# Dilated attention: tokens by residue, v stationary, projections by pairs of heads between the units

## The chip, the cores and the metric

One core of a Trainium2 chip runs the whole program. The metric is the device time of one launch in microseconds (us), as a median of several runs.

## What is computed

The reference is a chain of blocks on x of 256 tokens by 1024 features, all in fp32: a first block of two layers (attention, short convolution, gated linear attention, and a mixture that gathers rows of two large tables), and a second block with four SwiGLU stages, one retention stage and one dilated attention stage. The change is in the dilated stage. Cut to what matters, for 3 groups with dilation 1, 4 and 16, 16 heads of 64 features:

```python
proj = (h @ w_in).reshape(B, S, N_GROUPS, 3, H_A, DH_A)      # 1024 -> 9216: q, k, v of 3 groups
for g, (window, dilation) in enumerate(DILATED_GROUPS):      # keys at a multiple of the dilation only,
    o, lse = dilated_group(q, k, v, bias_g, dilation, radius)  # at most 64 steps away
wts = jax.nn.softmax(jnp.stack(lses, axis=0), axis=0)
o = jnp.einsum('gbsh,gbshd->bshd', wts, jnp.stack(outs, axis=0))
return o.reshape(B, S, D_A) @ w_out
```

The bias depends on the distance of key and query (32 buckets, a table per group and head). Weighting the groups' softmaxes by their sums is the same as one softmax over the keys of all three groups.

## The kernel before

The engines have one instruction stream each and wait for each other by semaphores. The dilated stage stands between two SwiGLU stages. Its steps:

1. **Norm and turn.** `natural_to_hT` turns the normalised x by 16 transposes on TensorE into hT (features on partitions, 256 tokens along the row); `hT_banks` copies it out of PSUM. Bias rows: three matmuls with a one-hot table (L866) make the bias by distance for 16 heads; GpSimd's queue stores them in device memory (L2069) and loads the windows of the first two heads (L2072).
2. **Projections, all of them.** Three turns (one a group) of six chunks of weights, 1024 rows by 512 columns, 2 MB each. Four chunks give q and k turned (`chunk_transposed`, L479: weights stationary, hT moving, 256 columns), two give v (`chunk_natural`, L460: hT stationary, 512 columns moving). ScalarE and VectorE copy the banks out in turn (L1907, L1910 and L1476, L1479). SyncE's queue loads the chunks into two slots of `w` by turns (`fill`, L2140); a slot is given back by `release` at the first matmul of the chunk after.
3. **The loop over 32 units**, a unit being one head and 128 queries. `scores` (L886): three matmuls, one a group, 64 rows deep, all 256 keys moving. VectorE scales and adds the bias window (L1491, 768 columns), takes the maximum (L1495) and negates it (L1497). ScalarE takes the exponential with its sum (L1915). TensorE turns the six 128x128 blocks (`transpose_into`, L493), ScalarE and VectorE copy them to pT2 (L1920, L1505), and six matmuls with pT2 stationary and v moving, 64 columns (L905), give the unit's output, which VectorE divides by the sum into o2 (L1512). The scores run two units ahead. ScalarE's queue loads the bias window of the head after next (`load_bias`, L1894), 384 values a partition and group.
4. **Output.** `natural_to_hT(o2)` turns the outputs, and two chunks of the output matrix follow (L460, 64 matmul instructions), then the norm of the result (L1670 and after).

Every fp32 matmul is two MATMUL instructions in the trace, each with its weight load; a transpose is one.

## Time and profile before

| | |
|---|---|
| median of 3 runs | 3673.68 us (3665.81 to 3679.16) |
| profiled execution | 3668.74 us |
| its span | 3666.9 us |
| TensorE busy | 3223.9 us, 88% of the span |
| VectorE, ScalarE, GpSimd busy | 1344.4, 577.6, 1238.1 us |
| chain that ended last | TensorE 57%, issue 12%, GpSimd 12%, DMA 10%, VectorE 7% |
| lines of the loop, busy | L886 90.6 us, L905 90.2 us, L493 53.1 us |

The span is one execution seen by the profiler. A page of the profile gives busy time by engine and by line; PEclk is the share of TensorE's full clock (2.4 GHz) that was granted, so that 0.50 is 1.2 GHz. A line can be a helper's that several stages call: L479 and L460 are also the retention stage's.

### The profile page before, as it was taken

To read this page: it belongs to the slowest core of one execution; us is meant where nothing else is said; L and a number is where in the kernel's file an instruction comes from. 1 tells how busy PE (TensorE), PEld (TensorE's weight loads), DVE (VectorE), ACT (ScalarE), POOL (GpSimd) and SP (SyncE) were. 2 spreads that over 40 slices of the span, in tenths; PEclk is the share of its full clock that TensorE was granted. 3 is DMA by queue.
4 is the path that set the end of the run, shared out by engine and by line. 5 is a ranking of instruction groups with operands and counts; after the bars stand their busy time and mean duration, and the time that the engine had idled before them with its cause. 6 is when DMAs were issued, how large, how long until landed. Compare 5 with 4: busy or idle time off the path is not lost.

```text
span 3666.9 us, 30357 instructions
## 1 busy us (share of the span) xinstructions
PE 3223.9 (88%) x10810; PEld 1887.8 (51%) x10810; DVE 1344.4 (37%) x3227; ACT 577.6 (16%) x1359; POOL 1238.1 (34%) x1110
## 2 busy tenths in 40 slices
PE   7678987998888888676899899999898998996898
PEld 4334432443434433222477677786676777443676
DVE  4475756666466755655200100342101001204100
ACT  3122221222222221111100000121000001012000
POOL 1275776867677776777300000000000000200000
PEclk9788999999998999999999899656999999998999
DMA  6699999999999999999644334111454444441452
GB/s 208 243 354 345 398 404 406 362 375 382 404 406 363 397 388 404 348 365 353 239 137 159 131 140 160 56 40 66 150 170 136 150 138 151 145 130 64 142 168 95
DMA packets 361377, 886.80 MB, mean 242 GB/s; under 512 B 28763, under 2 KB 125051, under 8 KB 361132
## 3 DMA queue, kind: packets, MB, share of 16 engines
q0 software_dynamic: 150976, 550.54, 39.1%
q1 hardware_dynamic: 201600, 326.22, 26.0%
q10 hardware_dynamic: 8684, 8.54, 0.7%
q8 instruction: 65, 1.06, 0.1%
q14 instruction: 52, 0.43, 0.0%
HBM read 884.07 MB, written 1.15 MB: 241 GB/s over the span
## 4 chain that ended last, share of the span: by engine, by line
PE 57%; issue 12%; POOL 12%; DMA 10%; DVE 7%; ACT 1%; another core or an unknown queue 1%; POOLq 0%; DVEq 0%; SPq 0%; ACTq 0%
PE pb L820 13%; PE pb L797 9%; PE pb L460 9%; DMA arena<-in_peer_v,arena 7%; PE pb L835 6%; PE pb L479 6%; POOL arena L2040 6%; POOL arena L2049 5%; PE pb L544 5%; PE pb L905 2%; PE pb L886 2%; DMA arena<-in_peer_u,arena 2%; DVE arena L1405 1%; PE pb L600 1%; PE pb L493 1%
## 5 line engine op out<-in xcount | busy, mean ns | idle before, releaser
L797 PE MATMUL pb<-arena,hT 128*128 128x512 f32 x2048 | 1001.9, 625 | 199.8 <-DMA arena<-in_peer_v,arena 145.6
L1405 DVE CUSTOM_DVE_ANT_0 arena<-arena,xn 128x1024 f32<-128x1024 f32 x512 | 626.7, 1234 | 431.0 <-DMA arena<-in_peer_u,arena 400.8
L797 PEld LDWEIGHTS pb<-arena,hT 128*128 128x128 f32 x2048 | 382.0, 197 | 748.5 <-issue 673.8
L2049 POOL DMA_INDIRECT arena<-in_peer_v,arena x512 | 571.9, 1117 | 256.2 <-issue 126.8
L2040 POOL DMA_INDIRECT arena<-in_peer_u,arena x512 | 573.0, 1119 | 231.0 <-issue 147.6
L820 PE MATMUL pb<-hT,arena 128*128 128x256 f32 x2816 | 616.6, 380 | 3.3 <-ACT hT L1656 3.3
L2001 POOL TENSOR_TENSOR st<-st,mhalf 128x2 f32<-128x2 f32 (+2 forms) x33 | 27.6, 837 | 1685.6 <-DVE st L1043 1526.4
L820 PEld LDWEIGHTS pb<-hT,arena 128*128 128x128 f32 x2816 | 536.1, 191 | 93.1 <-issue 17.2
L544 PE MATMUL pb<-arena,hT 128*128 128x512 f32 x768 | 359.4, 613 | 12.8 <-issue 5.0
L1453 DVE TENSOR_TENSOR arena<-arena,pb 128x256 f32<-128x256 f32 x88 | 37.1, 421 | 824.7 <-ACT arena L1882 824.7
L835 PE MATMUL pb<-arena 128*128 128x512 f32 x704 | 308.6, 592 | 0.0
L460 PE MATMUL pb<-arena,hT 128*128 128x512 f32 x704 | 305.1, 595 | 1.7 <-ACT xn L1656 0.8
L544 PEld LDWEIGHTS pb<-arena,hT 128*128 128x128 f32 x768 | 148.3, 197 | 197.3 <-issue 184.4
L479 PE MATMUL pb<-hT,arena 128*128 128x256 f32 x1024 | 223.2, 381 | 0.8 <-ACT hT L1656 0.8
L460 PEld LDWEIGHTS pb<-arena,hT 128*128 128x128 f32 x704 | 134.3, 191 | 169.1 <-issue 166.6
L835 PEld LDWEIGHTS pb<-arena 128*128 128x128 f32 x704 | 133.8, 190 | 151.3 <-issue 149.3
L479 PEld LDWEIGHTS pb<-hT,arena 128*128 128x128 f32 x1024 | 195.4, 191 | 30.3 <-issue 2.6
L1854 ACT ACTIVATE hT<-tab,arena 128x128 f32<-128x128 f32 x512 | 172.1, 390 | 213.1 <-DVE arena L1418 77.7
L1882 ACT ACTIVATE arena<-pb 128x256 f32<-128x256 f32 x88 | 33.7, 383 | 824.2 <-PE pb L820 824.2
L905 PEld LDWEIGHTS pb<-arena 128*128 128x128 f32 x384 | 84.3, 329 | 21.4 <-issue 19.5
L886 PE MATMUL pb<-arena 64*128 64x256 f32 x192 | 90.6, 641 | 1.0 <-DVE arena L1479 1.0
L905 PE MATMUL pb<-arena 128*128 128x64 f32 x384 | 90.2, 425 | 1.1 <-ACT arena L1920 1.1
(279 smaller groups left out, 1871.5 us busy)
## 6 DMA issues: line engine op xcount, KB each, us to landing
arena<-in_w_in SPq DMA_DIRECT2D x48, 1024.0 KB
arena<-in_ffn_w_gate SPq DMA_DIRECT2D x44, 1024.0 KB, 7.2
arena<-in_ffn_w_up SPq DMA_DIRECT2D x44, 1024.0 KB, 9.6
arena<-in_ffn_w_down SPq DMA_DIRECT2D x44, 1024.0 KB, 5.1
arena<-in_attn_w_in SPq DMA_DIRECT2D x18, 2048.0 KB, 7.9
arena<-in_peer_w_q SPq DMA_DIRECT2D x32, 1024.0 KB
arena<-in_ret_w_in SPq DMA_DIRECT2D x16, 2048.0 KB, 9.0
arena<-in_w_out SPq DMA_DIRECT2D x16, 1024.0 KB
```

The lines of the kernel that those rows point to most:

```text
L460: ins = nc.tensor.matmul(o, src[:, k, t * P:(t + 1) * P], wk[:, k, :], start=first and k == 0, stop=last and k == KD - 1)
L479: ins = nc.tensor.matmul(o[:, 0:SEQ], wk[:, k, m * P:(m + 1) * P], hT[:, k, :], start=k == 0, stop=k == KD - 1)
L544: ins = nc.tensor.matmul(o, h1[:, part * (KD // 2) + k, :], wk[:, k, :], start=part == first and k == 0, stop=part != first and k == KD // ...
L797: ins = nc.tensor.matmul(pb[:, 2 * t + half, :], diag[:, n % DIAGS, :], vrow[:, n % RING, half * CH:(half + 1) * CH], start=n % PICKS == 0 ...
L820: ins = nc.tensor.matmul(o[:, g * SEQ:(g + 1) * SEQ], wk[:, g, k, m * P:(m + 1) * P], hT[:, k, :], start=k == 0, stop=k == KD - 1)
L835: ins = nc.tensor.matmul(pb[:, 2 * t + half, :], ffh[:, s, m, t * P:(t + 1) * P], wd[:, s, m, half * CH:(half + 1) * CH], start=j == 0 and ...
L886: ins = nc.tensor.matmul(o, qT2[r, g * KD + h // 2, t * P:(t + 1) * P], kT2[r, g * KD + h // 2, :], start=True, stop=True)
L905: ins = nc.tensor.matmul(o[:, 0:ADH], pT2[:, j, :], v2[:, kt, g * D + h * ADH:g * D + (h + 1) * ADH], start=j == 0, stop=j == 5)
L1405: V.tensor_tensor_reduce(out=row, in0=row, in1=xn[:, n // PICKS % NT, :], scale=1.0, scalar=0.0, op0=ALU.mult, op1=ALU.add, accum_out=hdot ...
L1854: A.activation(diag[:, n % DIAGS, :], ident, ACT.Copy, scale=wgt[:, u % 4, k:k + 1]).then_inc(diag_ready, 1)
L2040: G.indirect_dma_start(out=urow[:, n % RING, :], out_offset=None, in_=table_u, in_offset=bass.IndirectOffsetOnAxis(ap=eid[:, u % 4, k:k + ...
L2049: G.indirect_dma_start(out=vrow[:, n % RING, :], out_offset=None, in_=table_v, in_offset=bass.IndirectOffsetOnAxis(ap=eid[:, u % 4, k:k + ...
```

## The change

- **Tokens by residue modulo 4.** hT is copied out of the banks with its tokens in the order of their residue modulo 4 (`by_residue`, `from_tokens`). For dilation 4 and 16 a query has keys only among the tokens of its own residue, so 128 queries (two residues) take 128 keys there. A unit has 512 key columns instead of 768, four blocks to turn instead of six, four matmuls with v instead of six. The outputs go back into the order of tokens in VectorE's copy to oT (`outputs`).
- **Normalised probabilities.** VectorE multiplies the probabilities by the reciprocal of their sum before they are turned (`normalised`).
- **v stationary.** `weighted` has v stationary (128 x 64) and pT2 moving (128 columns); the output comes out turned, four units into one bank, so no `natural_to_hT(o2)` is left: oT is what the output projection needs.
- **Projections by pairs of heads.** The weights come as 128 columns each (one pair of heads of q, k or v of one group): nine DMAs of 512 KB a pair, four into slot 0 and five into slot 1 (which reaches into the space of the SwiGLU's down weights, so the first of these waits for the end of the SwiGLU). A pair's projections are four steps (`projections`): three, then three matmul groups of 256 columns, then two groups of 384 columns. Pair 0's stand ahead of the loop; those of pair p + 1 lie one step in each of pair p's four units.
- **Bias.** The rows are cut into 12 blocks of 64 a head; SyncE's queue loads four windows a pair (64 partitions x 12 x 64 values), behind the weights.
- `natural_to_hT` gives back the last weight slot at its first transpose (in all stages).

```diff
-bias = part(2, NG, HANK)
-ssc = part(3, NG, SEQ)
-pT2 = part(NG * NT, P)
-o2 = part(NT, D)
-onehot = o2.rearrange("p t n -> p (t n)")[:, 0:NG * TOEPW]
-buckets = pT2.rearrange("p j q -> p (j q)")[:, 0:NG * AH]
+bias = part(4, WINDOW * STEPS)
+ssc = part(3, KEYS)
+pT2 = part(KEYS)
+oT = part(KD, SEQ)
+onehot = part(ROWW)
+buckets = part(NG * AH)
+wqk = arena[:, SLOT:SLOT + 2 * KD * P].rearrange("p (m k n) -> p m k n", m=2, k=KD)
+wv = arena[:, SLOT + 2 * KD * P:SLOT + 5 * KD * P].rearrange("p (g k n) -> p g k n", g=NG, k=KD)
...
+def window(h, rh):
+    return bass.AP(tensor=scratch.tensor, offset=h * ROWW + rh * P, ap=[[1, STEPS], [P, WINDOW], [1, STEPS]])
...
                 j = b % 2 * NT + t
                 ins = nc.tensor.transpose(banks[b // 2][:, j * P:(j + 1) * P], src[:, t, b * P:(b + 1) * P], ident)
+                if t == 0 and b == 0:
+                    release(ins)
...
+        slot[0] = 0
...
-        with turns(pe, NG, {given[0]: 10, given[1]: 10, filledw[0]: 48, filledw[1]: 48}):
-            for _ in range(4):
-                chunk_transposed()
-            for _ in range(2):
-                chunk_natural(hT, (0, 1))
-        pe.wait_ge(took[0], given[0].at() + 2)
-        pe.wait_ge(took[1], given[1].at() + 2)
-        units = [(h, t) for h in range(AH) for t in range(NT)]
+        def keys_queries(ms, wk, last):
+            for m in ms:
+                e = m % 2
...
+                    ins = nc.tensor.matmul(o, wk[:, m, k, :], hT[:, k, :], start=k == 0, stop=k == KD - 1)
+                    if k == 0:
+                        release(ins)
+                ins.then_inc(filled[e], 1)
+            if last is not None:
+                spent[0] = last
...
+            for k in range(KD):
+                ins = nc.tensor.matmul(o, hT[:, k, t * P:(t + 1) * P], wv[:, :, k, :], start=k == 0, stop=k == KD - 1)
...
+        def projections(step):
+            if step == 0:
+                pe.wait_ge(w_ready[0], filledw[0].add(64))
+                keys_queries((0, 1, 2), wa, None)
+            elif step == 1:
+                keys_queries((3,), wa, 0)
+                pe.wait_ge(w_ready[1], filledw[1].add(80))
+                keys_queries((0, 1), wqk, None)
+                marks.append((given[0].n, given[1].n))
+            else:
+                values(step - 2)
+                if step == 3:
+                    spent[0] = 1
+                    marks.append((given[0].n, given[1].n))
...
-                o = pflat[:, (u % 2) * D + g * SEQ:(u % 2) * D + (g + 1) * SEQ]
-                ins = nc.tensor.matmul(o, qT2[r, g * KD + h // 2, t * P:(t + 1) * P],
-                                       kT2[r, g * KD + h // 2, :], start=True, stop=True)
+            if u % 4 == 0:
+                for e in range(2):
+                    pe.wait_ge(took[e], marks[u // 2][e] + 2)
+            for g, cols, keys in ((0, slice(0, SEQ), slice(0, SEQ)), (1, slice(SEQ, SEQ + P), slice(t * P, (t + 1) * P)),
+                                  (2, slice(SEQ + P, KEYS), slice(t * P, (t + 1) * P))):
+                ins = nc.tensor.matmul(pb[:, u % 2, cols], qT2[r, g * KD + h // 2, t * P:(t + 1) * P],
+                                       kT2[r, g * KD + h // 2, keys], start=True, stop=True)
             ins.then_inc(pe_dve, sums.one())
+        def weighted(u):
+            h, t = divmod(u, NT)
+            pair = u // 4
+            if u % 4 == 0:
+                for e in range(2):
+                    pe.wait_ge(took[e], marks[2 * pair + 1][e] + 2)
+                if pair >= 2:
+                    pe.wait_ge(outs_taken, pair - 1)
+            pe.wait_ge(took[0], turned[u] + 2)
+            o = pb[(h % 2) * ADH:(h % 2 + 1) * ADH, 2 + pair % 2, t * P:(t + 1) * P]
+            for j, (g, kt) in enumerate(((0, 0), (0, 1), (1, t), (2, t))):
+                ins = nc.tensor.matmul(o, v2[:, kt, g * D + h * ADH:g * D + (h + 1) * ADH],
+                                       pT2[:, j * P:(j + 1) * P], start=j == 0, stop=j == 3)
+            if u % 4 == 3:
+                ins.then_inc(outs_summed, 1)
+        turned = []
+        for step in range(4):
+            projections(step)
         scores(0)
         scores(1)
-        for u, (h, t) in enumerate(units):
-            pe.wait_ge(act_pe, from_act.add(1))
-            flat = ssc[:, u % 3, :, :].rearrange("p g k -> p (g k)")
-            transpose_into(0, [flat[:, j * P:(j + 1) * P] for j in range(4)])
-            transpose_into(1, [flat[:, j * P:(j + 1) * P] for j in range(4, 6)])
-            if u + 2 < len(units):
+        for u in range(AH * NT):
+            pe.wait_ge(dve_pe, from_dve.add(1))
+            transpose_into(0, [ssc[:, u % 3, j * P:(j + 1) * P] for j in range(4)])
+            turned.append(given[0].n)
+            if u // 4 + 1 < PAIRS:
+                projections(u % 4)
+            if u + 2 < AH * NT:
                 scores(u + 2)
-            pe.wait_ge(took[0], given[0].at() + 2)
-            pe.wait_ge(took[1], given[1].at() + 2)
-            pe.wait_ge(took[1], given[1].add(1))
-            o = ring(1)
-            for j in range(6):
-                g, kt = j // 2, j % 2
-                ins = nc.tensor.matmul(o[:, 0:ADH], pT2[:, j, :],
-                                       v2[:, kt, g * D + h * ADH:g * D + (h + 1) * ADH],
-                                       start=j == 0, stop=j == 5)
-            ins.then_inc(filled[1], 1)
-        natural_to_hT(o2)
+            weighted(u)
+        pe.wait_ge(scores_read, AH * NT)
         for c in range(2):
-            ins = chunk_natural(hT, None, banks=(c, 2 + c))
...
+                    if c == 0 and t == 0 and k >= KD - 2:
+                        pe.wait_ge(outs_taken, k + 1)
+                    ins = nc.tensor.matmul(pb[:, c + 2 * t, :], oT[:, k, t * P:(t + 1) * P], wk[:, k, :],
+                                           start=k == 0, stop=k == KD - 1)
+                    if t == 0 and k == 0:
+                        release(ins)
...
-        dve.wait_ge(bias_first, 32)
+        def normalised(u):
+            r = st[:, 28 + u % 3:29 + u % 3]
+            dve.wait_ge(act_dve, from_act.add(1))
+            V.reciprocal(r, st[:, 24 + u % 3:25 + u % 3]).then_inc(own_dve, own.one())
+            dve.wait_ge(own_dve, own.at())
+            V.tensor_scalar(ssc[:, u % 3], ssc[:, u % 3], r, None, ALU.mult).then_inc(dve_pe, 1)
...
+            dve.wait_ge(outs_summed, pair + 1)
...
         scores(1)
-        for u, (h, t) in enumerate(units):
...
+        normalised(0)
+        for u in range(AH * NT):
+            if u + 1 < AH * NT:
+                normalised(u + 1)
+            if u % 4 == 0 and u:
+                outputs(u // 4 - 1)
+            if u // 4 + 1 < PAIRS:
+                projections(u // 4 + 1, u % 4)
+            if u + 2 < AH * NT:
                 scores(u + 2)
-            dve.wait_ge(own_dve, own.at())
-            dve.wait_ge(filled[1], got.add(1))
-            V.tensor_scalar(o2[:, t, h * ADH:(h + 1) * ADH], bank()[:, 0:ADH], r, None, ALU.mult).then_inc(took[1], 1)
-        dve.wait_ge(took[1], got.at() + 2)
-        told().then_inc(dve_pe, NT)
-        hT_banks()
+        outputs(PAIRS - 1)
...
-        hT_banks(hT)
-        with turns(act, NG, {got: 10}) as g:
...
+        for c in (0, 2):
+            act.wait_ge(filled[0], got.add(1))
+            A.activation(by_residue(hT[:, 2 * c:2 * c + 2, :]), from_tokens(bank()), ACT.Copy).then_inc(took[0], 1)
...
+        exponentials(0)
+        exponentials(1)
         for u in range(AH * NT):
-            h, t = divmod(u, NT)
...
-            if t == 0 and 0 < h < AH - 1:
-                load_bias(h + 1)
-            act.wait_ge(filled[0], got.add(1))
-            A.activation(pT2[:, 0:4, :], bank().rearrange("p (j q) -> p j q", j=4), ACT.Copy).then_inc(took[0], 1)
-        hT_banks(hT)
+            taken(pT2[:], wide(KEYS))
+            if u // 4 + 1 < PAIRS:
+                projections(u // 4 + 1, u % 4)
+            if u + 2 < AH * NT:
+                exponentials(u + 2)
...
-        pool.dma_start(scratch, xnflat[0:AH, 0:NG * TOEPW]).then_inc(toep_stored, 16)
-        pool.wait_ge(toep_stored, 16)
-        for h in range(2):
-            pool.dma_start(bias[:, h, :, :], window(h)).then_inc(bias_first, 16)
+        pool.dma_start(scratch[:, 0:NBLOCK * P], xnflat[0:AH, 0:NBLOCK * P]).then_inc(toep_stored, 16)
...
-        with turns(sp, NG, {fills[0]: 3, fills[1]: 3}) as g:
-            for c in range(6):
-                fill(chunk(a["attn_w_in_2"][0], g * 3 * D + c * CH))
...
+        def refill(s, srcs, dsts):
+            sp.wait_ge(w_free[s], fills[s].add(1))
+            for src, dst in zip(srcs, dsts):
+                sp.dma_start(dst, src).then_inc(w_ready[s], 16)
...
+        def biases(pair):
+            if pair >= 2:
+                sp.wait_ge(scores_read, 4 * (pair - 1))
+            for h in (2 * pair, 2 * pair + 1):
+                for rh in range(2):
+                    sp.dma_start(bias[rh * STEPS:(rh + 1) * STEPS, h % 4, :].rearrange("p (b c) -> p b c", b=WINDOW),
+                                 window(h, rh)).then_inc(bias_ready[pair % 2], 16)
+        for pair in range(PAIRS):
+            c = slice(pair * P, (pair + 1) * P)
+            refill(0, [win[:, g, m, :, c] for g in range(2) for m in range(2)], [wa[:, m] for m in range(4)])
+            if pair == 0:
+                sp.wait_ge(pe_dve, mark["sums"][posts[0] - 1])
+            refill(1, [win[:, 2, m, :, c] for m in range(2)] + [win[:, g, 2, :, c] for g in range(NG)],
+                   [wqk[:, m] for m in range(2)] + [wv[:, g] for g in range(NG)])
+            if pair == 0:
+                sp.wait_ge(toep_stored, 16)
+                biases(0)
+            if pair + 1 < PAIRS:
+                biases(pair + 1)
```

TensorE, the loop before, from the end of the projections (L886 scores, L493 turning, L905 weighting; one turn of the loop is three rows):

```order
L460 MATMUL pb<-arena,hT 128x512 x8
L142 REGISTER_ALU
L142 COMPARE_AND_BRANCH
L886 MATMUL pb<-arena 128x256 x6
L493 MATMUL pb<-tab,arena 128x128 x6
L886 MATMUL pb<-arena 128x256 x3
L905 MATMUL pb<-arena 128x64 x6
L493 MATMUL pb<-tab,arena 128x128 x6
L886 MATMUL pb<-arena 128x256 x3
L905 MATMUL pb<-arena 128x64 x6
```

TensorE with the change, from the end of pair 0's projections (L938 scores, L506 turning, L893 q and k, L905 values, L953 weighting):

```order
L905 MATMUL pb<-arena,hT 128x384 x16
L938 MATMUL pb<-arena 128x256
L938 MATMUL pb<-arena 128x128 x2
L938 MATMUL pb<-arena 128x256
L938 MATMUL pb<-arena 128x128 x2
L506 MATMUL pb<-tab,arena 128x128 x4
L893 MATMUL pb<-hT,arena 128x256 x24
L938 MATMUL pb<-arena 128x256
L938 MATMUL pb<-arena 128x128 x2
L953 MATMUL pb<-arena 64x128 x4
L506 MATMUL pb<-tab,arena 128x128 x4
L893 MATMUL pb<-hT,arena 128x256 x24
```

Each turning is now followed by 24 (in two of four units) or by 8 wide projection matmuls, of 256 or of 384 columns, and then by the narrow scores and weighting. The last four units have none between.

SyncE's queue with the change, from the last SwiGLU piece through the first pairs:

```order
L2300 DMA arena<-in_ffn_w_down 128x2x1024
L150 REGISTER_ALU
L150 COMPARE_AND_BRANCH
L2316 DMA arena<-in_attn_w_in 128x8x128 x9
L2325 DMA arena<-bias_rows 64x12x64 x8
L2316 DMA arena<-in_attn_w_in 128x8x128 x9
L2325 DMA arena<-bias_rows 64x12x64 x4
L2316 DMA arena<-in_attn_w_in 128x8x128 x9
L2325 DMA arena<-bias_rows 64x12x64 x4
```

The bias windows of the pair after next stand ahead of that pair's weights, on the same queue.

## Rows read from the trace of the kernel before

**Rows 1.** Dilated stage, windows: us, busy PE, PEld, DVE, ACT, POOL; PEclk, DMA, GB/s.

```profile
2058.20:2309.00 250.80, 249.86 (x961) 183.34 (x960) 15.02 (x31) 14.06 (x31) 2.08 (x3) 0.99 0.44 156
2309.00:2530.90 221.90, 217.86 (x769) 175.68 (x769) 91.03 (x193) 48.44 (x96) 0.00 (x0) 0.51 0.11 38
2530.90:2535.40 4.50, 3.67 (x17) 3.30 (x17) 1.38 (x2) 1.20 (x2) 0.00 (x0) 0.50 0.00 0
2535.40:2564.90 29.50, 29.46 (x64) 12.69 (x64) 0.00 (x0) 0.01 (x1) 0.00 (x0) 0.94 0.42 143
```

**Rows 2.** Timeline, TensorE, one unit of the loop and the start of the next.

```profile
2332.04 2.82 PE L905 MATMUL pb<-arena 128*128 128x64 f32 x12
2334.66 1.49 PE L493 MATMUL pb<-tab,arena 128*128 128x128 f32 x6
2336.07 2.93 PE L886 MATMUL pb<-arena 64*128 64x256 f32 x6
```

**Rows 3.** Timeline, ScalarE, copies out of the projections' banks.

```profile
2135.88 0.60 ACT L1910 ACTIVATE arena<-pb 128x512 f32 x1 [13.12 <-PE pb L460]
...
2173.84 0.38 ACT L1907 ACTIVATE arena<-pb 128x256 f32 x1 [6.51 <-PE pb L479]
```

**Rows 4.** Timeline, TensorE, narrow matmuls at the full clock.

```profile
2309.05 2.83 PE L886 MATMUL pb<-arena 64*128 64x256 f32 x12 [0.98 <-DVE arena L1479]
...
566.70 1.05 PE L768 MATMUL pb<-arena 128*128 128x128 f32 x8
...
478.08 1.04 PE L557 MATMUL pb<-tab,xn 128*128 128x128 f32 x8
```

**Rows 5.** Timeline, from the last projection into the loop.

```profile
2310.69 0.96 DVE L1491 SCALAR_TENSOR_TENSOR arena<-pb,arena 128x768 f32<-128x768 f32 x1 [1.79 <-PE pb L886]
2311.68 0.95 DVE L1495 TENSOR_REDUCE st<-arena 128x1 f32<-128x768 f32 x1
...
2312.86 0.93 ACT L1915 ACTIVATE arena<-arena,st 128x768 f32<-128x768 f32 x1 [9.64 <-DVE st L1497]
...
2313.94 1.54 PE L493 MATMUL pb<-tab,arena 128*128 128x128 f32 x6 [2.07 <-ACT arena L1915]
```

**Rows 6.** Windows, a gap in an earlier stage, and the start of the output projection.

```profile
466.00:470.00 4.00, 1.92 (x4) 0.61 (x4) 1.23 (x2) 0.00 (x0) 3.31 (x3) 1.00 1.04 400
470.00:474.00 4.00, 3.68 (x5) 1.32 (x6) 1.23 (x2) 0.00 (x0) 3.16 (x3) 0.57 1.03 407
474.00:478.00 4.00, 3.49 (x8) 1.28 (x8) 1.74 (x2) 0.00 (x0) 3.37 (x5) 1.00 1.03 410
2535.40:2539.00 3.60, 3.60 (x5) 1.53 (x6) 0.00 (x0) 0.00 (x0) 0.00 (x0) 0.50 0.04 11
```

**Rows 7.** Timeline, the start of the stage on TensorE and SyncE's queue.

```profile
2011.14 270.85 SPq L2140 DMA_DIRECT2D arena<-in_attn_w_in  x18
...
2048.55 3.65 PE L506 MATMUL pb<-tab,xn 128*128 128x128 f32 x16 [10.90 <-DVE xn L1014]
...
2058.23 17.00 PE L479 MATMUL pb<-hT,arena 128*128 128x256 f32 x71
2059.62 15.07 SPq L2140 DMA_DIRECT2D arena<-in_attn_w_in  x2
```

**Rows 8.** DMA: the page's issues, size each, us to landing.

```profile
arena<-in_attn_w_in SPq DMA_DIRECT2D x18, 2048.0 KB, 7.9
```

**Rows 9.** DMA queue in 2100 to 2300 us: packets, MB, share of 16 engines.

```profile
q1 hardware_dynamic: 15147, 30.56, 43.7%
```

**Rows 10.** DMA in 20 to 28 us: packets by size, then the queue.

```profile
DMA packets 3267, 0.85 MB, mean 106 GB/s; under 512 B 2641, under 2 KB 3169, under 8 KB 3267
q1 hardware_dynamic: 3267, 0.85, 47.2%
```

**Rows 11.** Groups by line, TensorE weight loads of 128 and of 32 columns.

```profile
L600 PEld LDWEIGHTS pb<-arena 128*32 128x32 f32 x1024 | 45.8, 132 | 31.0 <-issue 29.9 <-DVE cells L993 0.8
...
L590 PEld LDWEIGHTS pb<-arena 128*128 128x128 f32 x48 | 7.6, 200 | 16.3 <-issue 10.3 <-ACT arena L1682 6.0
```

161 lines of the change are left out of this document (102 added, 59 removed).

## The prediction

> **What bounds the stage now.** I read the windows of the stage first. From the first projection to the norm of the result it takes 250.8 + 221.9 + 4.5 + 29.5 = 506.7 us [rows 1]. TensorE is busy in all but some 6 us of it, so VectorE and ScalarE (91 and 48 us busy in the loop) set nothing, and only TensorE's own work counts. The two long parts differ in one thing: the projections run at a granted clock of 0.99, the loop at 0.51 [rows 1]. The timeline of a unit shows 2.82 + 1.49 + 2.93 us of matmuls back to back [rows 2], 6.9 us a unit, and the clock does not come back although there is no gap. So the loop pays twice: for 768 columns of scores where two groups need only a third or less of them, and for the half clock.
>
> **Projections.** The same columns are multiplied. A group of eight matmuls of 256 columns took half of 0.38 + 6.51 us (a bank for each reader), 3.45 us; two groups of 512 columns took 0.60 + 13.12 us [rows 3], so one of 384 takes 6.86 x 3/4 = 5.15 us. A pair has six and two: 31.0 us; eight pairs 248 us. That is what the three turns took, less the wait behind the last copy.
>
> **A unit in the loop, at the full clock.** Twelve score instructions of 256 columns took 2.83 us, 0.22 each without the drain; eight of 128 columns took 1.05 us and eight transposes 1.04 us, 0.125 each [rows 4]. New scores: 2 x 0.22 + 4 x 0.125 = 0.94; turning 4 x 0.125 = 0.5; weighting 8 x 0.125 = 1.0. With seams 2.5 us. Units 0 to 27 have a projection step between: 28 x 2.5 = 70 us. Weighting with v stationary is not in the trace; the bounds are the 0.107 us in which 128 columns move at the rate of the projections (13.72 us for 32 instructions of 512) and the 0.125 us of the rows, and I take the upper, since a weight load hides badly behind 128 columns.
>
> TensorE: Matmul & The Clock Gate (step 1 of "Step-by-step" in Part 2) of the Trainium skill says that a weight load's time scales with the stationary operand's columns, so 64 columns should load faster; by that the weighting is 8 x 0.107 us a unit and the sum 4 to 5 us less. The trace agrees in direction: 132 ns for 32 columns, 200 ns for 128 [rows 11].
>
> What lies behind this on the other engines is covered. VectorE's scaling of 768 columns took 0.96 us and its maximum 0.95 [rows 5]; for 512 columns that is 0.64 each, with two reciprocals or negations of 0.15 and a new multiply of at most 0.64: 2.3 us, and up to 0.9 us of projection copies, against the 7.6 us of the shortest such unit. If that cover is gone (the last four units) it is close to TensorE's own time. The copies with tokens in another order cost at most a few tenths, once.
>
> **Start of the loop.** Before, the first two scores took 2.8 us and TensorE then sat 2.07 us for the first exponential [rows 5]. Now the first scores take 1.9 us, and the chain has more links: VectorE's part of unit 0 (1.6 us), then of unit 1 ahead of the reciprocal and the multiply of unit 0, with the exponential beside it. From the first score to the first transpose 5.9 us, so TensorE idles 4.0. The clock will fall there, as it did in a gap of 2.4 us elsewhere (0.57 in the four us after it); half clock lasted 3.6 us when wide matmuls followed [rows 6]: 1.7 us lost. Sum 7.6 us.
>
> **The last four units** have nothing between. I take the half clock: turning 1.0 (four of six in 1.49), scores 1.96 (a third of 2.93, and four instructions at 0.25), weighting 1.9 (eight of twelve in 2.82) [rows 2]: 4.85 us. Two units have scores; the last two have none and wait 1.0 us for the copy to pT2: 3.9 us. Together 17.5, less 1.1 before the clock falls: 16.4 us.
>
> **End.** The turning of o2 goes, 4.5 us [rows 1]. The last outputs are copied while the output projection's first six blocks run; 0.5 us, and 29.5 us as before, the slow first microseconds included.
>
> **Start of the stage, and the queue.** Before, the first chunk was fetched at 2011, long ahead [rows 7]; now slot 0 can only be refilled after the first transpose (2048.6), and the old release reached the queue 1.4 us later (2058.23 to 2059.62) [rows 7]. So nine DMAs start at 2050. What do runs of 512 B cost? 2 KB packets took 0.437 x 200 us x 16 / 15147 = 92 ns of an engine [rows 9]; packets of 260 B on average 0.472 x 8 x 16 / 3267 = 18.5 ns [rows 10]. A line between them gives 29 ns for 512 B. Of a 2 MB chunk's 7.9 us to landing [rows 8] 64 x 92 ns = 5.9 are packets, so 2.0 us are fixed. Slot 0, 4096 packets: 256 x 29 ns = 7.4 + 2.0, landed at 2060, where TensorE would be ready at 2058.5: I take 2 us (0 to 5).
>
> Later refills have deadlines. Slot 0 is given back in a pair's second step, but its refill stands behind the next bias windows, which wait for the scores of that unit. From those scores to the next pair's first step TensorE has 1.0 us of weighting, two units of 5.15 + 2.5 and a turning of 0.5, 16.9 us with seams; the chain is 1.0 us for VectorE, 1.4 us of queue, 192 x 18.5 ns = 3.6 us of windows, 7.4 us and 2.0: 15.4 us. Slot 1 is given back at the first step and wanted one such step, a unit's narrow part and one group later (10.35 + 2.5 + 3.45), after 16.3 us; 320 x 29 ns + 2.0 + 1.4 = 12.7 us. Both just fit; TensorE waits for neither, cost nothing, by 1.5 and 3.6 us.
>
> DMA: Bandwidth & Descriptors ("Specifications") of the Trainium skill speaks against this change: below 512 B a transfer is a read-modify-write, so the windows' 256 B runs would be no cheaper than 512 B ones. By that the windows take 2 us more a pair, and six pairs wait some 0.5 us, 3 us on the sum. Rows 10 do not bear out a higher price than 18.5 ns.
>
> **Sum.** 2 + 248 + 7.6 + 70 + 16.4 + 30 = 374 us in place of 506.7: 133 us less. The profiled execution took 3668.7 us, 5 us below the median; I take the 133 from the median: 3541 us. Best case: clock up at the end (-6), no gap to speak of at the start (-5), cheaper weighting (-5), weights in time (-2): 3523. A measurement here can tell some 0.3%, 11 us, from no change.
>
> **Rivals.**
> 1. *The clock dips in each narrow stretch.* Scores, weighting and turning follow each other for 2.5 us between wide matmuls. For: the loop before held 0.51 while 217.9 of 221.9 us were busy [rows 1], so such matmuls count little, and a gap of 2.4 us was enough for a fall [rows 6]. Against: these are not gaps, and 5 to 10 us of wide matmuls follow. Price: 3.5 us at half clock, 1.75 us, in 28 units: 49 us, 3590 us. Chance 0.2; with dips in some units only, in between.
> 2. *Weights late.* If a 512 B packet costs half of a 2 KB one, 46 ns, slot 0's chain is 19.8 us (2.9 late) and slot 1's 18.1 (1.8 late): 4.7 us for six pairs, 28 us, 3569; if the windows' packets cost as much, 60 us in all, 3601. For: shorter runs, two deadlines with little room. Against: rows 10. Chance 0.15.
> 3. *The slow side: packets cost by their number.* A pair has 9216 + 3072 packets, 768 an engine. At the 92 ns of a 2 KB packet they take 71 us, where TensorE needs 31 + 10 = 41: seven pairs at 30 us more, 208 us, 3749 us. It decides from 60 us a pair, 78 ns a packet. Rows 10 speak against it plainly. Chance 0.03.
> 4. *No gain worth the name*, because waits between the engines that I count as covered are in the path of every unit: 133 / 28, so 4.7 us a unit. VectorE now stands between exponential and turning, but it has a whole unit's time. Chance 0.02.
>
> **How the numbers follow.** Forecast 0.6 (3523 to 3560), rivals 0.2, 0.15, 0.03, 0.02. The range from 3522 to 3600 leaves out the third and fourth, the far end of the second, and what I have not thought of. Faster 0.95, same 0.02, slower 0.03.
>
> **What would show it.** From the first wide matmul to the end of the output projection some 374 us; granted clock near 1.00 in the units with projections and 0.5 in the last four; TensorE idle some 4 us once, after the first scores; 31.0 + 10.0 us a pair; queue share in the stage near 0.5, with no wait of TensorE for attn_w_in after the first. Wrong would be: PEclk under 0.9 through the loop (rival 1), a wait for the weights at each first or second step (2, 3), a TensorE idle before each turning (4), or weighting at more than 0.13 us an instruction.

## The result, and the profile after

The changed kernel takes 3539.45 us (median of 8 runs, 3531.58 to 3545.56), the kernel before 3672.45 us (8 runs, 3663.24 to 3679.16): ratio 0.9636, 95% interval 0.9619 to 0.9653. Forecast: 3541 us.

The profiled execution took 3536.82 us, its span is 3534.8 us: 132.1 us less than before. From the first transpose of this stage to the first of the next it took 394.8 us in place of 527.0. So the whole difference lies in the stage; in what follows "the stage" is this stretch.

Windows of the changed kernel: the first four microseconds of pair 0's projections and their rest; the start of the loop in two pieces; the 28 units with projections; the last four units; the output projection. Columns as in [rows 1], to which they answer.

```profile
2057.00:2061.00 4.00, 4.00 (x10) 3.15 (x11) 0.00 (x0) 0.00 (x0) 0.53 (x1) 0.50 1.01 276
2061.00:2089.00 28.00, 28.00 (x115) 22.07 (x114) 1.27 (x3) 2.92 (x5) 0.00 (x0) 0.98 0.71 172
2091.50:2095.50 4.00, 1.26 (x10) 1.01 (x8) 3.19 (x10) 0.91 (x3) 0.00 (x0) 1.00 0.00 0
2095.50:2099.50 4.00, 3.48 (x11) 2.94 (x12) 1.12 (x3) 1.32 (x3) 0.00 (x0) 0.60 0.08 20
2100.00:2389.90 289.90, 289.90 (x1389) 225.47 (x1387) 77.40 (x199) 46.47 (x109) 0.00 (x0) 1.00 0.53 130
2389.90:2402.40 12.50, 8.87 (x62) 6.86 (x61) 6.23 (x17) 4.48 (x10) 0.00 (x0) 1.00 0.00 0
2402.40:2430.10 27.70, 27.70 (x65) 12.06 (x64) 0.62 (x1) 0.00 (x0) 0.00 (x0) 1.00 0.46 152
```

TensorE is busy in all 289.9 us of the long part, at the full clock, where the loop before stood at 0.51. The half clock appears twice, for some four microseconds each: in pair 0's projections and at the start of the loop. The first is a remainder: TensorE had stood at 0.50 since the stage's first transpose at 2046 us. So it had in the kernel before, where the windows read 0.50 up to 2060 us and 0.72 from 2060 to 2062, some 3 us into the projections.

The timeline of TensorE from the wait for the first weights, then over the loop's start and its first units, and the last units:

```profile
2046.07 3.65 PE L519 MATMUL pb<-tab,xn 128*128 128x128 f32 x16 [10.91 <-DVE xn L1088]
...
2056.98 5.39 PE L893 MATMUL pb<-hT,arena 128*128 128x256 f32 x12 [0.73 <-DMA arena<-in_attn_w_in]
...
2090.74 2.02 PE L938 MATMUL pb<-arena 64*128 64x256 f32 x12
2096.02 0.94 PE L506 MATMUL pb<-tab,arena 128*128 128x128 f32 x4 [3.26 <-DVE arena L1597]
2096.75 11.97 PE L893 MATMUL pb<-hT,arena 128*128 128x256 f32 x48
2108.66 1.14 PE L938 MATMUL pb<-arena 64*128 64x256 f32 x6
2109.73 1.09 PE L953 MATMUL pb<-arena 128*64 128x128 f32 x8
2110.74 0.66 PE L506 MATMUL pb<-tab,arena 128*128 128x128 f32 x4
2111.24 10.53 PE L893 MATMUL pb<-hT,arena 128*128 128x256 f32 x48
...
2395.80 1.09 PE L953 MATMUL pb<-arena 128*64 128x128 f32 x8 [0.84 <-ACT arena L1793]
...
2399.00 1.09 PE L953 MATMUL pb<-arena 128*64 128x128 f32 x8 [1.53 <-ACT arena L1793]
...
2402.38 4.13 PE L981 MATMUL pb<-arena 128*128 128x512 f32 x9
```

From 2108.66 to 2111.24 a unit's narrow part takes 2.58 us (scores 1.07, weighting 1.01, turning 0.50), against 2.82 + 1.49 + 2.93 us before [rows 2]. No idle time stands at any of these lines. The groups of L893 and L953 over the whole span, and DMA in 2052 to 2380 us (queue, then issues), answer to [rows 11], [rows 8] and [rows 9]:

```profile
L893 PE MATMUL pb<-hT,arena 128*128 128x256 f32 x768 | 172.3, 385 | 0.7 <-DMA arena<-in_attn_w_in 0.7
L893 PEld LDWEIGHTS pb<-hT,arena 128*128 128x128 f32 x768 | 147.6, 194 | 22.3 <-DMA arena<-in_attn_w_in 2.1
...
L953 PEld LDWEIGHTS pb<-arena 128*64 128x64 f32 x256 | 27.1, 136 | 7.9 <-ACT arena L1793 4.5
```

```profile
q1 hardware_dynamic: 98630, 44.94, 56.1%
...
arena<-in_attn_w_in SPq DMA_DIRECT2D x68, 512.0 KB, 7.1
```

0.7 us is all that TensorE waited for weights (2.1 us by its weight loads), and it is the first wait. A packet took 0.561 x 328 us x 16 / 98630 = 29.8 ns of an engine.

### The profile page after: what moved, and what is told of

It is laid out like the page before. It is cut to its first block, busy times and chain, and to the rows that moved or that the text cites. A ratio compares the mean times of both kernels' runs of the same rounds, so it can differ in the third digit from the quotient of the medians.

```text
span 3534.8 us, 29890 instructions
## 1 busy us (share of the span) xinstructions
PE 3091.0 (87%) x10668; PEld 1789.7 (51%) x10668; DVE 1330.3 (38%) x3235; ACT 569.9 (16%) x1359; POOL 1256.1 (36%) x1108
## 4 chain that ended last, share of the span: by engine, by line
PE 57%; POOL 13%; issue 13%; DMA 7%; DVE 7%; ACT 2%; another core or an unknown queue 1%; SPq 0%; POOLq 0%; DVEq 0%; ACTq 0%
PE pb L835 13%; PE pb L812 11%; PE pb L850 6%; POOL arena L2157 6%; PE pb L473 6%; POOL arena L2166 6%; PE pb L559 6%; PE pb L893 5%; DMA arena<-in_peer_v,arena 4%; DMA arena<-in_peer_u,arena 2%; PE pb L905 2%; PE pb L492 2%; PE pb L615 1%; PE pb L938 1%; DVE arena L1486 1%
## 5 line engine op out<-in xcount | busy, mean ns | idle before, releaser
L812 PE MATMUL pb<-arena,hT 128*128 128x512 f32 x2048 | 995.0, 621 | 200.0 <-DMA arena<-in_peer_v,arena 134.0
L812 PEld LDWEIGHTS pb<-arena,hT 128*128 128x128 f32 x2048 | 379.0, 196 | 744.2 <-issue 682.8
L2166 POOL DMA_INDIRECT arena<-in_peer_v,arena x512 | 579.2, 1131 | 254.1 <-issue 125.5
L2157 POOL DMA_INDIRECT arena<-in_peer_u,arena x512 | 585.4, 1143 | 211.9 <-issue 152.6
L835 PE MATMUL pb<-hT,arena 128*128 128x256 f32 x2816 | 616.6, 380 | 3.3 <-ACT hT L1760 3.3
L835 PEld LDWEIGHTS pb<-hT,arena 128*128 128x128 f32 x2816 | 536.1, 191 | 93.0 <-issue 17.2
L559 PE MATMUL pb<-arena,hT 128*128 128x512 f32 x768 | 366.0, 622 | 24.0 <-issue 12.3
L559 PEld LDWEIGHTS pb<-arena,hT 128*128 128x128 f32 x768 | 149.9, 200 | 212.5 <-issue 194.9
L850 PEld LDWEIGHTS pb<-arena 128*128 128x128 f32 x704 | 133.8, 190 | 151.3 <-issue 149.2
L473 PE MATMUL pb<-arena,hT 128*128 128x512 f32 x448 | 192.7, 592 | 0.8 <-ACT xn L1760 0.8
L893 PE MATMUL pb<-hT,arena 128*128 128x256 f32 x768 | 172.3, 385 | 0.7 <-DMA arena<-in_attn_w_in 0.7
L893 PEld LDWEIGHTS pb<-hT,arena 128*128 128x128 f32 x768 | 147.6, 194 | 22.3 <-DMA arena<-in_attn_w_in 2.1
L1793 ACT ACTIVATE arena<-pb 128x512 f32<-128x512 f32 (+3 forms) x164 | 79.3, 483 | 474.2 <-PE pb L893 126.4
L473 PEld LDWEIGHTS pb<-arena,hT 128*128 128x128 f32 x448 | 85.0, 190 | 107.3 <-issue 106.2
L905 PE MATMUL pb<-arena,hT 128*128 128x384 f32 x256 | 85.0, 486 | 0.0
L519 PE MATMUL pb<-tab,xn 128*128 128x128 f32 x96 | 21.5, 417 | 64.3 <-DVE xn L1088 64.3
```

Source lines behind the costliest of these rows:

```text
L473: ins = nc.tensor.matmul(o, src[:, k, t * P:(t + 1) * P], wk[:, k, :], start=first and k == 0, stop=last and k == KD - 1)
L559: ins = nc.tensor.matmul(o, h1[:, part * (KD // 2) + k, :], wk[:, k, :], start=part == first and k == 0, stop=part != first and k == KD // ...
L812: ins = nc.tensor.matmul(pb[:, 2 * t + half, :], diag[:, n % DIAGS, :], vrow[:, n % RING, half * CH:(half + 1) * CH], start=n % PICKS == 0 ...
L835: ins = nc.tensor.matmul(o[:, g * SEQ:(g + 1) * SEQ], wk[:, g, k, m * P:(m + 1) * P], hT[:, k, :], start=k == 0, stop=k == KD - 1)
L850: ins = nc.tensor.matmul(pb[:, 2 * t + half, :], ffh[:, s, m, t * P:(t + 1) * P], wd[:, s, m, half * CH:(half + 1) * CH], start=j == 0 and ...
L893: ins = nc.tensor.matmul(o, wk[:, m, k, :], hT[:, k, :], start=k == 0, stop=k == KD - 1)
```

## The experiments

The 133 us can come from three places: the clock that the loop before had lost, the smaller units, and the strewing, by which is meant that the projections of the next pair lie one step in each unit and no longer all ahead of the loop. Units with nothing between them are called bare. The runs separate the three. Each is timed against the kernel before, beside it on the same chip. The edits are against the changed kernel, or where it is said against the kernel before.

### e2_gap_filled: the kernel before, with its gap filled

Against the kernel before. Six matmuls of 256 columns whose result nobody reads, between the first two scores and the first turning.

```diff
                 scores(1)
+                for n in range(6):
+                    nc.tensor.matmul(pb[:, 7, 0:SEQ], hT[:, n % KD, 0:P], hT[:, n % KD, :], start=True, stop=True)
                 for u, (h, t) in enumerate(units):
```

> The kernel before, with six extra matmuls of 256 columns (2.6 us) after the first two scores, where TensorE sat idle for 2.07 us; their result is never read. Theory A (the gap alone costs the clock): the loop runs at 1.00 and some 3.6 to 4 us a unit in place of 6.9, about 3575 us. Rival B (the old narrow form, 64 columns moving and loads of 128, is too light for the full clock): the clock falls within the first units and the time is that of before, 3672 us.

3554.97 us, ratio 0.9700 (0.9670 to 0.9730). The stage took 422.9 us, 104 us less than before. Timeline of TensorE and windows of the start and of the rest of the loop:

```profile
2300.52 2.83 PE L886 MATMUL pb<-arena 64*128 64x256 f32 x12 [0.98 <-DVE arena L1481]
2303.28 2.86 PE L893 MATMUL pb<-hT 128*128 128x256 f32 x12
2305.97 0.82 PE L493 MATMUL pb<-tab,arena 128*128 128x128 f32 x6
2306.72 1.56 PE L886 MATMUL pb<-arena 64*128 64x256 f32 x6
2308.21 1.55 PE L907 MATMUL pb<-arena 128*128 128x64 f32 x12
```

```profile
2300.50:2306.00 5.50, 5.48 (x25) 4.52 (x26) 3.73 (x5) 1.03 (x2) 0.00 (x0) 1.00 0.01 1
2306.00:2422.80 116.80, 114.77 (x769) 95.82 (x768) 82.33 (x189) 47.47 (x94) 0.00 (x0) 1.00 0.22 72
```

The same instructions as in [rows 2] now take 3.63 us a unit in place of 6.9, at a clock of 1.00 to the end of the loop; the turning of o2 and the output projection behind it ran at the full clock too, the latter in 27.7 us. So a gap of 2.07 us at the start of the loop [rows 5] had cost the kernel before the full clock for the 220 us that followed. Twelve extra instructions give back 104 of the change's 132 us.

### e5_burst_in_unit_8: the same loop at either level

Against the kernel before. Gap left as it is, twelve wide matmuls in unit 8 alone.

```diff
                     pe.wait_ge(took[1], given[1].at() + 2)
+                    if u == 8:
+                        for n in range(12):
+                            nc.tensor.matmul(pb[:, 4 + 2 * (given[0].n % 2), 0:SEQ], hT[:, n % KD, 0:P], hT[:, n % KD, :],
+                                             start=True, stop=True)
                     pe.wait_ge(took[1], given[1].add(1))
```

> The kernel before with its gap at the start of the loop left as it is, and twelve extra matmuls of 256 columns in the ninth unit (some 8 us, part of it at half clock); their result is never read. Theory A (the old narrow matmuls hold whichever level they find): units 0 to 8 at 6.9 us and clock 0.50, the 23 after the burst at 3.63 us and 1.00; 222 us become about 62 + 8 + 84 = 154, and the turning and the output projection gain 5: 73 us less, ratio 0.980. Rival B (the level reached at the start of the loop decides, or the old form is too light to keep what it is given in mid-loop): back at 0.50 within a few units, ratio 1.00 to 1.002.

3593.82 us, ratio 0.9811 (0.9775 to 0.9847); the stage took 456.3 us. Windows before, in and after the burst:

```profile
2310.00:2370.00 60.00, 59.42 (x204) 47.26 (x204) 24.68 (x53) 14.11 (x29) 0.00 (x0) 0.50 0.12 40
2370.00:2376.70 6.70, 6.70 (x25) 5.72 (x25) 2.06 (x3) 0.00 (x0) 0.00 (x0) 0.78 0.00 0
2376.70:2450.00 73.30, 73.30 (x487) 60.99 (x487) 52.22 (x118) 30.20 (x60) 0.00 (x0) 1.00 0.23 81
```

204 instructions in 60 us ahead of the burst, 487 in 73 us behind it, of the same kind and without a gap on either side. The old loop neither loses nor wins the clock; it keeps what it has. That fits e2, whose fill at the start held to the end.

### e10_gap_part: a third of the fill

Against the kernel before. As e2_gap_filled, with two matmuls in place of six.

```diff
-                for n in range(6):
+                for n in range(2):
```

> The kernel before with two extra matmuls of 256 columns (0.9 us) after the first two scores in place of six, so that TensorE still sits idle for 1.2 us. Theory (only the length of the idle stretch matters, and 1.2 us between busy stretches left the clock up in an earlier stage): clock 1.00 through the loop, ratio 0.970 as with six. Rival (any fall in this loop is kept for good, and 1.2 us of idle time is enough for one where the neighbours are narrow): ratio 1.00.

3566.4 us, ratio 0.9741 (0.9711 to 0.9771). In the profiled execution (3556.96 us) the stage took 423.8 us, and the clock did not fall. TensorE's timeline:

```profile
2296.30 2.83 PE L886 MATMUL pb<-arena 64*128 64x256 f32 x12 [0.98 <-DVE arena L1481]
2299.06 1.13 PE L893 MATMUL pb<-hT 128*128 128x256 f32 x4
2301.20 0.88 PE L493 MATMUL pb<-tab,arena 128*128 128x128 f32 x6 [1.01 <-ACT arena L1917]
```

An idle time of 1.01 us here, with one of 0.98 us ahead of the scores as before, did not cost the clock in that execution. Two of the four runs took 3572.66 and 3575.58 us, one 3560.14 us. Their mean granted clock over the whole span was 0.949 and 0.946, against 0.953 and 0.952 in the other two, so somewhere they stood at the half clock for longer; where, was not recorded. Executions of e3 (3588.92 us, 0.947) and e6 (3566.39 us, 0.948) stand out in the same way without such a part fill. So this run says that a part of the fill was enough once, not that it is safe. The expectation of 0.970, as with six, lies just outside the interval, and the interval overlaps that of e2.

### e9_wide_values: the old loop with wider weighting

Against the kernel before, gap left in. The weighting moves v of both heads of a pair, 128 columns, and the unit's 64 are taken from them.

```diff
-                        ins = nc.tensor.matmul(o[:, 0:ADH], pT2[:, j, :],
-                                               v2[:, kt, g * D + h * ADH:g * D + (h + 1) * ADH],
+                        ins = nc.tensor.matmul(o[:, 0:P], pT2[:, j, :],
+                                               v2[:, kt, g * D + h // 2 * P:g * D + (h // 2 + 1) * P],
...
-                    V.tensor_scalar(o2[:, t, h * ADH:(h + 1) * ADH], bank()[:, 0:ADH], r, None, ALU.mult).then_inc(took[1], 1)
+                    V.tensor_scalar(o2[:, t, h * ADH:(h + 1) * ADH], bank()[:, h % 2 * ADH:(h % 2 + 1) * ADH], r, None, ALU.mult).then_inc(took[1], 1)
```

> The kernel before, gap and all, with 128 columns of v moving in each weighting matmul in place of 64 (the other head's half of the result is not used). By the half-clock rates this costs 0 to 0.5 us a unit. Theory C (what lets the changed kernel's unstrewn loop climb back from 0.50 and not the old one is the weighting's form, 64 columns behind a load of 128 being mostly load): the clock comes back within some units and the loop then runs near 3.8 us a unit: ratio 0.97 to 0.975. Rival D (it is the whole unit, the scores and loads as well): the loop stays at 0.50, ratio 1.00 to 1.005.

3557.90 us, ratio 0.9704 (0.9680 to 0.9728); the profiled execution took 3570.26 us, its stage 431.6 us. Windows from the turning behind the gap:

```profile
2311.00:2326.50 15.50, 15.44 (x54) 12.41 (x54) 6.64 (x14) 3.33 (x8) 0.00 (x0) 0.50 0.11 39
2326.50:2340.00 13.50, 13.50 (x82) 11.06 (x82) 8.76 (x21) 5.74 (x12) 0.00 (x0) 0.95 0.16 58
2340.00:2421.90 81.90, 81.90 (x539) 68.39 (x538) 59.84 (x134) 33.23 (x66) 0.00 (x0) 1.00 0.25 84
```

The gap cost the clock as before, but after some 16 us it came back by itself and stayed, as theory C had it; a unit then took 3.65 us. The only difference from the kernel before is that the twelve weighting instructions of a unit move 128 columns instead of 64. They cost next to nothing at the full clock: a group took 1.60 us where e2's took 1.55. What the chip asks for before it gives the level back, this pair of kernels does not tell.

### e1_unstrewn: the new units without projections between

All eight pairs' projections ahead of the loop, as before; units, layout and weights as changed.

```diff
-                for step in range(4):
-                    projections(step)
+                for _ in range(PAIRS):
+                    for step in range(4):
+                        projections(step)
                 scores(0)
...
-                    if u // 4 + 1 < PAIRS:
-                        projections(u % 4)
```

VectorE's and ScalarE's streams are changed alike, and the bias windows follow the last weights.

> The changed kernel with all eight pairs' projections ahead of the loop, so that the 32 units follow each other without wide matmuls between. Theory A (the clock keeps the level it has: the narrow matmuls hold either, and the idle time of TensorE at the start of the loop pulls it down): granted clock 0.50 through the loop as in the kernel before, 4.85 us a unit, 155 us where the strewn kernel has 92: about 3600 us. Rival B (the new narrow form, 128 columns moving, holds or regains the full clock by itself, as the last four units of the changed kernel at 1.00 suggest): about 3.1 us a unit, 3545 to 3555 us.

3547.04 us, ratio 0.9694 (0.9663 to 0.9725). The stage took 414.7 us, 20 us more than with strewing, and not the 63 us more (155 against 92) of theory A, a loop at 0.50. Rival B holds, once the clock is back. Windows of the first scores and the gap, of what followed, and of the rest of the loop, then TensorE's timeline there and VectorE's for one unit:

```profile
2297.60:2303.30 5.70, 2.09 (x14) 1.76 (x13) 4.21 (x11) 1.48 (x4) 0.00 (x0) 0.80 0.01 1
2303.30:2314.00 10.70, 10.70 (x40) 8.41 (x40) 4.52 (x13) 2.98 (x8) 0.00 (x0) 0.50 0.02 5
2314.00:2411.90 97.90, 79.78 (x527) 62.72 (x525) 64.12 (x177) 37.50 (x86) 0.00 (x0) 1.00 0.34 70
```

```profile
2318.77 1.09 PE L953 MATMUL pb<-arena 128*64 128x128 f32 x8 [0.55 <-ACT arena L1791]
...
2322.07 1.06 PE L953 MATMUL pb<-arena 128*64 128x128 f32 x8 [0.56 <-ACT arena L1791]
```

```profile
2318.27 0.17 DVE L1594 RECIPROCAL st<-st 128x1 f32<-128x1 f32 x1 [0.88 <-ACT arena L2024]
2318.47 0.49 DVE L1596 TENSOR_SCALAR arena<-arena,st 128x512 f32<-128x512 f32 x1
2318.87 0.42 DVE L1576 SCALAR_TENSOR_TENSOR arena<-pb,arena 128x256 f32<-128x256 f32 x1
2319.20 0.41 DVE L1580 SCALAR_TENSOR_TENSOR arena<-pb,arena 128x256 f32<-128x256 f32 x1
2319.72 0.69 DVE L1586 TENSOR_REDUCE st<-arena 128x1 f32<-128x512 f32 x1
2320.44 0.15 DVE L1588 TENSOR_SCALAR st<-st 128x1 f32<-128x1 f32 x1
```

The new units bring the clock back after 10.7 us. Then TensorE is busy for only 79.8 of 97.9 us. From one weighting to the next it is 3.3 us, of which 0.55 is a wait for ScalarE's copy. The ring that sets this stands in VectorE's rows: reciprocal, multiply, the next unit's scaling in two parts, maximum, negation; then 0.88 us without work until ScalarE's exponential of that unit is through, 3.2 us in all. Bare, the smaller unit is bounded by that ring: 3.2 to 3.3 us, only 0.3 to 0.4 us shorter than the old unit at the full clock (3.63). Between projections the ring has 7.8 us or more (5.25 + 2.58), and TensorE's own 2.58 us is what counts.

### e6_unstrewn_filled: the same with its gap filled

As e1_unstrewn, with nine wide matmuls behind the first scores.

```diff
                 scores(1)
+                pe.wait_ge(took[0], given[0].at() + 2)
+                pe.wait_ge(took[1], given[1].at() + 2)
+                for n in range(9):
+                    nc.tensor.matmul(pb[:, 7, 0:SEQ], hT[:, n % KD, 0:P], hT[:, n % KD, :], start=True, stop=True)
```

> The changed kernel unstrewn, with nine extra matmuls of 256 columns (3.9 us) in the gap of 3.6 us at the start of its loop. Without them the clock was 0.50 for 10.7 us and the first units took 4.94 us in place of 3.28. Theory A: no fall, some 5 us less than unstrewn, ratio 0.968. Rival (the idle 0.5 to 0.9 us in each bare unit pull the clock down in time anyway): no gain, ratio 0.9694 or above.

3546.03 us, ratio 0.9706 (0.9667 to 0.9745). The stage took 410.2 us, 4.5 us less than e1's, and the clock stayed at 1.00; the timing alone, 0.9706 against 0.9694 with overlapping intervals, does not tell the two apart. By the profile theory A holds. The loop still takes 3.2 us a unit: the ring, not the clock, is what strewing hides.

### e3_six_blocks: strewn, but with the old number of narrow instructions

Each score, turning and weighting of the groups with dilation is done twice, so that a unit issues six blocks' work again on TensorE; the result is unchanged.

```diff
                                                kT2[r, g * KD + h // 2, keys], start=True, stop=True)
+                        if g:
+                            ins = nc.tensor.matmul(pb[:, u % 2, cols], qT2[r, g * KD + h // 2, t * P:(t + 1) * P],
+                                                   kT2[r, g * KD + h // 2, keys], start=True, stop=True)
...
+                    for n in (2, 3):
+                        nc.tensor.matmul(o, v2[:, t, n * D + h * ADH - D:n * D + (h + 1) * ADH - D],
+                                         pT2[:, n * P:(n + 1) * P], start=True, stop=True)
...
-                    transpose_into(0, [ssc[:, u % 3, j * P:(j + 1) * P] for j in range(4)])
+                    transpose_into(0, [ssc[:, u % 3, j * P:(j + 1) * P] for j in (2, 3, 0, 1, 2, 3)], (2, 3, 0, 1, 2, 3))
```

> The changed kernel with TensorE's narrow work of 768 columns in each unit: the scores, turnings and weightings of groups 1 and 2 are issued twice (each first result is overwritten). By the rates measured in the changed kernel (0.157 us a score instruction, 0.125 a turning, 0.127 a weighting) a unit gets 4 x 0.157 + 2 x 0.125 + 4 x 0.127 = 1.39 us longer, 44 us in all: 3584 us, granted clock 1.00 between the projections. Rival (the narrow stretch, now 4.0 us long, makes the clock dip in each unit): another 1.7 us a unit, near 3635 us.

3564.28 us, ratio 0.9756 (0.9712 to 0.9800); the stage took 428.2 us in its profiled execution, 33 us more than the changed kernel, at a clock of 1.00 from 2100 to 2390 us. One unit of it, from its scores to the next projections:

```profile
2189.62 0.92 PE L938 MATMUL pb<-arena 64*128 64x256 f32 x4
2190.38 0.38 PE L941 MATMUL pb<-arena 64*128 64x128 f32 x2
2190.60 0.38 PE L938 MATMUL pb<-arena 64*128 64x128 f32 x2
...
2193.30 10.53 PE L893 MATMUL pb<-hT,arena 128*128 128x256 f32 x48
```

The narrow part takes 3.68 us, 1.10 more than the 2.58 of the changed kernel, for ten added instructions: 0.11 us each. The expectation had 1.39, from rates between 0.125 and 0.157, and so 44 us in all; 28 times 1.10 is 31 us, and the rest of the 33 stands at the loop's two ends. The ratio is 0.0120 above that of the changed kernel, 44 us. But one execution of the four stands apart (3588.92 us, mean clock 0.947), and by the medians it is 3564.28 - 0.9636 x 3662.05 = 35.5 us. So the smaller unit is worth some 33 us once TensorE alone sets the pace. In e1 against e2 it was worth 8 us, and 13 with the gap of e1 filled (e6), since there the ring took over. Part of these is the turning of o2, which only the old kernel has (2.9 us in e2, from 2421.53 to 2424.47).

One comparison more: strewn with six blocks' work the stage takes 428.2 us, not less than the old kernel with its gap filled (e2, 422.9), though 2.8 us of it are an idle time at the loop's start that e2 does not have. Strewing by itself gained nothing here; its 20 us exist because the smaller unit, bare, waits for the ring.

### e4_half_runs: weights in runs of 256 bytes

Every weight DMA is cut in two halves of 64 columns: the same bytes in twice the packets.

```diff
-                        sp.dma_start(dst, src).then_inc(w_ready[s], 16)
+                        for e in (slice(0, ADH), slice(ADH, P)):
+                            sp.dma_start(dst[:, :, e], src[:, :, e]).then_inc(w_ready[s], 16)
```

The waits for the weights count 128 and 160 instead of 64 and 80.

> The changed kernel with each weight DMA cut into two of 64 columns, so runs of 256 B and twice the packets. Theory (a packet costs by its bytes, 18.5 ns for 256 B): a pair's weights take 21 us of an engine in place of 17, slot 0 late by at most 2 us a pair: 3540 to 3555 us. Rival (a packet of 256 B costs as much as one of 512 B, 29 ns): both slots late by some 6 us in each pair, about 3620 us.

3528.65 us, ratio 0.9628 (0.9599 to 0.9658), the stage 397.1 us: not slower than the changed kernel, so that neither the rival's delay came nor the small one of the theory. DMA in 2045 to 2380 us:

```profile
q1 hardware_dynamic: 172735, 45.35, 76.6%
```

A packet took 0.766 x 335 us x 16 / 172735 = 23.8 ns, more than the 18.5 ns of [rows 10]. Even with 172735 packets the queue keeps up; TensorE waits 3.2 us for weights in all, 2.3 of them at the start. Taking 23.8 ns for the changed kernel's 24,576 packets of windows (eight pairs of 3072), its other packets, nearly all of 512 B, come out at (98630 x 29.8 - 24576 x 23.8) / 74054 = 31.8 ns, an estimate.

### e7_shifted and e8_changed_again: the start of the loop

e7_shifted puts the next pair's first step ahead of the first turning, where TensorE idled, and every later step one unit earlier (the streams of the other engines alike); e8_changed_again is the changed kernel itself, timed beside it.

```diff
                 scores(1)
+                projections(0)
...
-                    if u // 4 + 1 < PAIRS:
-                        projections(u % 4)
+                    if (u + 1) // 4 + 1 < PAIRS:
+                        projections((u + 1) % 4)
```

> The changed kernel with every strewn step one unit earlier, so that pair 1's first step fills the gap at the start of the loop and the last five units are bare; the bias windows stand between the two slots' refills. Theory (the gap of 3.3 us and the 1.7 us lost to the half clock behind it go, one more bare unit costs 0.7): 4 us less than the changed kernel, ratio 0.9625. Rival (the refills, on another order in the queue, come late): slower than the changed kernel by some us a pair, with waits of TensorE for attn_w_in.

> The changed kernel as it is, on the same chip as the shifted one, to compare the two: ratio 0.9636 as before.

3526.55 us, ratio 0.9637 (0.9611 to 0.9664), against 3527.58 us, ratio 0.9647 (0.9620 to 0.9674): no difference that the timing shows. In the profiles e7's stage took 390.5 us and e8's 394.9, and TensorE's timeline of e7 has neither gap nor half clock at the loop's start (1.00 from 2080 us on):

```profile
2046.22 23.76 PE L893 MATMUL pb<-hT,arena 128*128 128x256 f32 x96 [2.41 <-DMA arena<-in_attn_w_in]
...
2080.24 2.02 PE L938 MATMUL pb<-arena 64*128 64x256 f32 x12
2082.18 10.63 PE L893 MATMUL pb<-hT,arena 128*128 128x256 f32 x48
2092.65 0.60 PE L506 MATMUL pb<-tab,arena 128*128 128x128 f32 x4
```

Some 4 us are there by single executions, below what the timing can tell. No version tried beats the changed kernel by more than that.

## Why the prediction was right, point by point

**The bound.** Only TensorE's work and its clock counted in the kernel before; [rows 1] showed both, and e2 and e5 confirm them. The full clock in the units came as forecast, but the wide matmuls that the prediction leaned on were not needed to hold it: e6's bare units kept 1.00, e1's came back to it. What the prediction did not do was divide the 133 us. The runs give it by stages: 527.0 before, 422.9 with the clock kept (e2, 104 us), 414.7 with the new units bare (e1, 8 us; it pays 3.6 us of gap and 10.7 us of half clock that e2 does not; with the gap filled, e6, 13 us; both include the 3 us of o2's turning), 394.8 strewn (20 us). The order matters: counted from the strewn side (e3), the smaller unit is worth 33.

**Projections.** Predicted 31.0 us a pair; a step of three groups of 256 columns takes 10.45 us and one of a single group of 384 columns 5.25: 2 x 10.45 + 2 x 5.25 = 31.4. Pair 0 took 33.8, since it begins with four microseconds at half clock. The sum left them out, for it was made from rows at the full clock.

**A unit.** Predicted 2.5 us, measured 2.58: scores 1.07 (0.94), turning 0.50 (0.5), weighting 1.01 (1.0). 28 units cost 72 us, not 70. That the two sums are so near is in part luck. The prediction charged every instruction of 128 columns 0.125 us and the changes from one kind to the next 0.06 us in all. By e3 one instruction more costs 0.11 us; so the sixteen of a unit and the two score instructions of 256 columns (0.22 each) come to 2.2 us, and the remaining 0.38 us of the 2.58 go with the changes of kind, an estimate. Of the two bounds that the prediction had for the weighting, 0.107 and 0.125, the added instructions are nearer to the lower, and the group as a whole (0.127) is at the upper. The rule of the Trainium skill (TensorE: Matmul & The Clock Gate, step 1 in Part 2), that a weight load's time goes with its columns, holds in direction only: a load of 64 columns took 136 ns on average, L893's of 128 columns 194, but one of 32 columns still 132 [rows 11]. And the load did not set the pace: in e3 two added turnings, with loads of 128 columns, took 0.21 us, and four added weighting instructions, with loads of 64, took 0.44 us, the same 0.11 each. So the sum by that rule, 4 to 5 us less, did not come.

**Start of the loop.** Predicted 7.6 us: 1.9 of scores, 4.0 idle, 1.7 lost to the half clock. Measured 2.0, 3.26 and 11.97 + 0.94 against 10.53 + 0.66, 1.7 with its seams: 7.0.

**The last four units** are the term that was most mis-sized. The step that failed is "I take the half clock": the window of the last four units shows 1.00, through idle times of up to 1.53 us. For the same reason the output projection began at the full clock, 27.7 us and not 30. They took 12.5 us, not 16.4, with TensorE busy for 8.9 of them and waiting in every unit for ScalarE's copy, as in e1's bare loop. The prediction had added up VectorE's part rightly (2.3 us, and in e1's rows 2.33), but left out the 0.88 us for which VectorE then waits for the exponential. The prediction's best case had the end as "clock up at the end (-6)"; the last units and the output together come to 6.2.

**Start of the stage.** Predicted 2 us (0 to 5), measured 10.91 from the first transpose to the first projection in place of 9.68 [rows 7]: 1.2. The landing of the weights sets it, not TensorE's wait for them: in e8, the same kernel, the bias rows' matmuls (L882) took 3.99 us in place of 5.70 and TensorE waited 2.56 us in place of 0.73, and the first projection came after 10.77 us all the same.

**The sum.** Without the start's 2 us it was 372; from 2057.0 to 2430.1 us are 373.1. The half clock of pair 0 (+2.4), the projections (+3.2) and the units (+2.2) went against the loop's start (-0.6), the last units (-3.9) and the output (-2.3). So the total is nearer than its terms, and that much is luck.

**Rival 1**, dips in every narrow stretch, did not happen: 1.00 in 2100 to 2390 us, in e3 too, where the narrow stretch is longer. **Rivals 2 and 3**, weights late and packets that cost by their number: 31.8 ns is near the 29 that the line through [rows 9] and [rows 10] gave, and e4, with 172735 packets in place of 98630, loses nothing. The Trainium skill's rule that transfers below 512 B become a read-modify-write (DMA: Bandwidth & Descriptors, "Specifications") is not borne out as a price of the single packet: one of 256 B took 23.8 ns, less than one of 512 B. Per byte it took half as much again (0.093 against 0.062 ns), and whether anything is read before it is written no run here shows. **Rival 4**, a wait in every unit's path, is absent from the changed kernel and present in e1, where TensorE waited 0.46 to 0.84 us in nearly every unit. The prediction named the cover, a whole unit's time; the projections are that cover.

## What to carry to other kernels

When a loop of small matmuls stands at half clock although TensorE never idles, look at its first microseconds: a gap there may have cost the clock, and a few matmuls that nobody reads, or real work moved into the gap, give it back for the whole loop. When a unit of work is made smaller, make sure that it is still bounded by the engine that was made faster; otherwise put other work of that engine between units, and the chain behind it is hidden. When two changes are made at once, run each alone: their worth here depended on the order in which they were counted.
